# Reordered weight chunks, bias transfers and first passes, with softmax scaling shared by two engines, in a transformer of four layers

## The edit

The order of the first passes, the places of chunks in the plan, the place of the bias transfers (fifth chunk of a plan entry that now begins one chunk earlier), the steps of some fillers, the order of one split and one rotation, and who scales the probabilities in units with two blocks are changed:

```diff
 def first_passes(N):
     order = FIRST_SHORT if N == SEQ else FIRST
-    head = order[0:4]
-    return [(k, i, 0) for k, i in head] + [(k, i, 1) for k, i in head] + [(k, i, part) for k, i in order[4:] for part in range(2)]
-CHAIN = {..., "b2.0.nm": (1, 1, 1, 1, 0), "b2.1.nm": (1, 1, 1, 1, 0)}
+    head, second, third, rest = order[0:4], order[4:6], order[6:8], order[8:]
+    def whole(groups):
+        return [(k, i, part) for k, i in groups for part in range(2)]
+    return ([(k, i, 0) for k, i in head] + [(k, i, 1) for k, i in head] + [(k, i, 0) for k, i in third] + whole(second)
+            + [(k, i, 1) for k, i in third] + whole(rest))
+CHAIN = {..., "b2.0.nm": (1, 1, 1, 1, 1), "b2.1.nm": (1, 1, 1, 1, 1)}
@@ fillers
-        for i, at in enumerate((6, 6, 7, 8)):
+        for i, at in enumerate((6, 7, 8, 9)):
             out[at].append(("tanh", 0, i))
-        for i, at in enumerate((7, 7, 8, 9)):
+        for i, at in enumerate((7, 8, 9, 10)):
             out[at].append(("gate", 0, i))
-        for piece, at in enumerate((5, 6, 7, 8)):
+        for piece, at in enumerate((5, 6, 12, 13)):
             out[at].append(("part", 0, piece))
     if nm == "b2.1.att":
-        for piece, at in enumerate((4, 5, 7, 8)):
+        for piece, at in enumerate((6, 7, 16, 17)):
             out[at].append(("part", 1, piece))
@@ weight_plan
-        plan += between[0:2] + [(f"b2.{l}.in", 2, KD * 256)] + between[2:]
+        plan += between[0:3] + [(f"b2.{l}.in", 1, KD * 256)] + between[3:]
         if l == 0:
-            plan += [("b2.0.in", 3, KD * 256)]
+            plan += [("b2.0.in", 4, KD * 256)]
         else:
-            plan += [("b2.1.in", 6, KD * 256)] + between[0:3] + [("b2.1.in", 1, KD * 256)] + between[3:]
+            plan += [("b2.1.in", 7, KD * 256)] + between[0:3] + [("b2.1.in", 1, KD * 256)] + between[3:]
@@ TensorE, first_features
-                    if part == 0 and k == 0 and i == 2:
-                        late_mods(4)
-                    if part == 0 and k == 2 and i == 0:
+                    if (k, i, part) == (2, 0, 0):
                         late_mods(6)
@@ TensorE, hold and norm_mods
+                state["held"] = []
                 if nm in ("b2.0.nm", "b2.1.nm"):
-                    state["held"] = [state["c"] + 2, state["c"] + 3]
+                    state["held"] = [state["c"] + 3]
+                state["skipped"] = list(state["held"])
-                    if a and state["c"] in state["held"]:
-                        state["c"] += len(state["held"])
+                    while a and state["c"] in state["skipped"]:
+                        state["c"] += 1
@@ TensorE, first_pieces
-                        if part == 0 and k == 0 and i == 2:
-                            late_mods(4)
-                        if part == 0 and k == 2 and i == 0:
-                            late_mods(6)
+                        if (k, i, part) in ((2, 0, 0), (2, 2, 0)):
+                            late_mods(4 if i == 0 else 6)
@@ GpSimd, normalise
-                    for i in range(2):
+                    for i in range(G - 1, 2):
@@ VectorE, attention
-                        for i in range(2 if nm.startswith("b1") else 0):
+                        for i in range(2 if nm.startswith("b1") else G - 1):
@@ VectorE, layer 1
                 if i == 4:
+                    split_chunk(projections[8])
                     rope_pieces("b2.1.heads")
-                    split_chunk(projections[8])
```

More of the change, by code:

```diff
@@ L91, in first_passes @@
     order = FIRST_SHORT if N == SEQ else FIRST
-    head = order[0:4]
-    return [(k, i, 0) for k, i in head] + [(k, i, 1) for k, i in head] + [(k, i, part) for k, i in order[4:] for part in range(2)]
-CHAIN = {"b2.0.n1": (1, 0, 2, 0, 3), "b1.1": (1, 0, 1, 0, 2), "b2.1.n2": (1, 0, 1, 0, 2), "b2.0.nm": (1, 1, 1, 1, 0), "b2.1.nm": (1, 1, 1, 1, 0)}
+    head, second, third, rest = order[0:4], order[4:6], order[6:8], order[8:]
[3 more added lines that the diff above has]
+            + [(k, i, 1) for k, i in third] + whole(rest))
+CHAIN = {"b2.0.n1": (1, 0, 2, 0, 3), "b1.1": (1, 0, 1, 0, 2), "b2.1.n2": (1, 0, 1, 0, 2), "b2.0.nm": (1, 1, 1, 1, 1), "b2.1.nm": (1, 1, 1, 1, 1)}
 SECOND_AT = {"b2.1.n1": 3, "b2.1.n2": 1}
```

## What the kernel has to compute

```python
def trunk_layer(xl, xc, c, c_ctx, prm, even, ctx_out, ropes):
    mod_l = adaln(c[:, None, :], prm)           # silu(cond) @ mod_w + mod_b, split in 9
    mod_c = adaln(c_ctx[None, None, :], prm)
    def half_ffn(x, m, name):
        sh, sc, g = m
        h = modulate(rms_norm_2(x, prm[name + "_norm"]), sh, sc)
        return x + 0.5 * g * swiglu(h, prm[name + "_w_in"], prm[name + "_w_out"])
    xl = half_ffn(xl, mod_l[0:3], "ffn1")
    xc = half_ffn(xc, mod_c[0:3], "ffn1")
    hl = modulate(rms_norm_2(xl, prm["mix_norm"]), mod_l[3], mod_l[4])
    hc = modulate(rms_norm_2(xc, prm["mix_norm"]), mod_c[3], mod_c[4])
    ol, oc = mixer(hl, hc, prm, ctx_out, ropes)  # layer 0: latent attention and a convolution;
    xl = xl + mod_l[5] * ol                      # layer 1: grouped and neighbourhood attention
    xl = half_ffn(xl, mod_l[6:9], "ffn2")
    ...
def _attend(q, k, v):
    s = jnp.einsum('bqhgd,bkhd->bhgqk', q, k).astype(jnp.float32) * scale
    p = jax.nn.softmax(s, axis=-1).astype(v.dtype)
    return jnp.einsum('bhgqk,bkhd->bqhgd', p, v)
```

## Where the time went without the edit

| | |
|---|---|
| median of three runs | 2567.03 us (2561.31 to 2568.67) |
| the profiled execution | 2564.23 us, span 2562.5 us |
| TensorE busy | 2481.9 us, 97% |
| TensorE weight loads | 2090.1 us, 82% |
| VectorE busy | 1313.4 us, 51% |
| ScalarE busy | 998.5 us, 39% |
| GpSimd busy | 51.0 us, 2% |
| mean granted TensorE clock | 0.987 |

### Profiler output for the unedited kernel

How to read it: one execution, slowest core, us unless ns; L and a number is a source line. 1 busy time by engine, 2 the same in 40 slices (tenths; PEclk the granted TensorE clock), 3 DMA queues, 4 the chain that set the end, 5 groups by cost and what they waited for, 6 DMA issues and landing times.

```text
span 2562.5 us, 40838 instructions
## 1 busy us (share of the span) xinstructions
PE 2481.9 (97%) x16888; PEld 2090.1 (82%) x16888; DVE 1313.4 (51%) x2034; ACT 998.5 (39%) x1520; POOL 51.0 (2%) x72
## 2 busy tenths in 40 slices
PE   8999999999999999999999999999999999888999
PEld 7998899998978888775457888887888887757999
DVE  5478766488664334336564443334333333365654
ACT  5346444466552122252355221224222224256432
POOL 0000000000000000000030000000000000021000
PEclk9999999999999999999999999999999999899999
DMA  6546455444442322235713332233232232533553
GB/s 252 182 170 242 167 182 192 157 179 163 149 156 82 116 99 89 100 109 177 280 50 148 105 103 97 83 122 140 92 122 83 79 111 99 178 136 121 173 192 107
DMA packets 66422, 357.61 MB, mean 140 GB/s; under 512 B 15440, under 2 KB 20688, under 8 KB 30032
## 3 DMA queue, kind: packets, MB, share of 16 engines
q1 hardware_dynamic: 66256, 355.25, 39.2%
HBM read 350.80 MB, written 1.05 MB: 137 GB/s over the span
## 4 chain that ended last, share of the span: by engine, by line
PE 89%; DVE 4%; DMA 3%; ACT 1%; SPq 1%; issue 1%; POOL 0%; DVEq 0%; ACTq 0%; POOLq 0%
PE psum L1336 16%; PE psum L1337 15%; PE psum L1338 15%; PE psum L831 11%; PE psum L868 7%; PE psum L870 6%; PE psum L869 6%; PE psum L950 1%; PE psum L956 1%; PE psum L951 1%; PE psum L1221 1%; DMA wring<-in_w_mod 1%; PE psum L981 1%; PE psum L983 1%; PE psum L1371 1%; PE psum L982 1%
## 5 line engine op out<-in xcount | busy, mean ns | idle before, releaser
L1922 ACT ACTIVATE w_hi<-wring 128x1024 fp32r<-128x1024 f32 (+1 forms) x240 | 273.2, 1142 | 524.2 <-PE psum L1338 517.7
L2542 DVE TENSOR_TENSOR w_lo<-wring,w_hi 128x1024 fp32r<-128x1024 f32 (+1 forms) x240 | 318.5, 1329 | 301.7 <-ACT w_hi L1922 301.3
L1336 PE MATMUL psum<-h_hi,w_hi 128*128 128x512 f32 (+1 forms) x1280 | 464.4, 363 | 0.0
L1338 PE MATMUL psum<-h_hi,w_lo 128*128 128x512 f32 (+1 forms) x1280 | 464.0, 363 | 0.0
L1337 PE MATMUL psum<-h_lo,w_hi 128*128 128x512 f32 (+1 forms) x1280 | 464.0, 363 | 0.0
L868 PE MATMUL psum<-h_hi,w_hi 128*128 128x256 f32 (+1 forms) x1176 | 355.9, 303 | 19.9 <-DVE ring_lo L2394 18.5
L870 PE MATMUL psum<-h_hi,ring_lo 128*128 128x256 f32 (+1 forms) x1176 | 350.8, 298 | 0.0
L869 PE MATMUL psum<-h_lo,w_hi 128*128 128x256 f32 (+1 forms) x1176 | 350.3, 298 | 0.0
L2394 DVE TENSOR_TENSOR ring_lo<-wring,w_hi 128x1024 fp32r<-128x1024 f32 x208 | 246.9, 1222 | 173.7 <-ACT w_hi L1798 171.6
L1338 PEld LDWEIGHTS psum<-h_hi,w_lo 128*128 128x128 f32 x1280 | 241.6, 189 | 37.5
L1336 PEld LDWEIGHTS psum<-h_hi,w_hi 128*128 128x128 f32 x1280 | 241.6, 189 | 37.4
(11 more groups left out here) (216 smaller groups left out, 3551.6 us busy)
## 6 DMA issues: line engine op xcount, KB each, us to landing
wring<-in_w_b_ffn_in SPq DMA_DIRECT2D x80, 1024.0 KB, 4.9
wring<-in_w_mod SPq DMA_DIRECT2D x72, 1024.0 KB, 5.1
wring<-in_w_b_ffn_out SPq DMA_DIRECT2D x64, 704.0 KB, 4.0
wring<-in_w_b_merge SPq DMA_DIRECT2D x24, 1024.0 KB, 4.9
wring<-in_w_b_out SPq DMA_DIRECT2D x16, 1024.0 KB, 4.9
wring<-in_w_b_in SPq DMA_DIRECT2D x16, 1024.0 KB, 5.0
wring<-in_w_b_q SPq DMA_DIRECT2D x12, 1024.0 KB, 5.0
wring<-in_w_b_k SPq DMA_DIRECT2D x12, 1024.0 KB, 4.8
```

Of the source, the lines that this page charges most:

```text
L1336: nc.tensor.matmul(acc, wh[:, k, :], rhs_hi[k], start=(k == 0), stop=False)
L1338: return nc.tensor.matmul(acc, wl[:, k, :], rhs_hi[k], start=False, stop=(k == n - 1))
L1922: A(part_piece(w_hi, q, i), raw_piece(c, i), ACT.Copy).then_inc(weights_rounded, 1)
L2542: V.tensor_tensor(part_piece(w_lo, q, i), raw_piece(c, i), part_piece(w_hi, q, i).bitcast(F32), ALU.subtract).then_inc(weights_split, 1)
```

## Expected

TensorE was taken to bound the kernel, busy 2481.9 of 2562.5 us. The terms -7.6 - 10.5 - 4 - 1.5 - 1 - 1 + 4 = -21.6 us gave about 2545 us, 8 times in 10 between 2533 and 2559.

## Timing with the edit

Faster: a run takes 1.3% less time than it did.

The changed kernel takes 2531.74 us (median of four runs, 2531.43 to 2533.69) against 2565.11 us for the kernel before (four runs): a ratio of 0.9872, 95% interval 0.9855 to 0.9889.

The account below looks back on a forecast made before the run.

Parts of the forecast that it names:

- Bias transfers: Layer 1: transfers queued one chunk sooner, about 25 us earlier, end TensorE's wait behind VectorE's additions: minus 10.5 us.
- Third projection chunk: Both mixer norms: it takes a slot free some 15 us earlier, ending TensorE's waits of 3.9 and 3.7 us: minus 7.6 us.
- Second projection chunk: Both mixer norms: it waits for a released modulation slot and may come late: plus 2 us in each.
- Granted clock: Clock below full in the stretches the change reaches: 5.9 us on their busy time, 4 counted as an estimate.
- Context units: VectorE's share halves GpSimd's scaling, against 2.0 us of TensorE's waiting there: 1 us counted as gain.
- Split before the rotation: Splitting the last projection chunk before the rotation takes most of 1.5 us of waiting: minus 1.5 us.
- First passes: Later use of the second chunk in the first passes: 1 us counted as gain.

## Looking back

### Why the prediction had the direction right and the size wrong

The main cause of the 33.4 us is that TensorE no longer waits, directly or through ScalarE, for weight pieces that came late: 13.3 us by issuing the bias transfers one chunk sooner, 6.1 + 4.9 = 11.0 us by the place of the chunks in the two mixer norms, and 5.4 us by the later steps of the weight pieces in layer 1's attention (each the time between equal counts of matmuls in the traces before and after). Each was shown by putting that part back alone: the bias transfers, and the kernel takes 2542.12 us and the wait of 11.1 us is back; the order of the chunks, 2541.93 us with waits of 3.9 and 3.7 us; the steps in layer 1's attention, 2536.48 us with ScalarE waiting 3.7 us for a chunk; against 2531.74 us with all of the change. By these medians the three parts are worth 10.4, 10.2 and 4.7 us. The bias transfers moved alone in the kernel before gave 2551.06 us against 2568.24 us.

The forecast was 21.6 us, 2545 us. Point by point:

- **Bias transfers.** The prediction read a wait of 10.5 us behind VectorE's additions and counted it, with a share of the lower clock, some 12.4 us (10.5 and 1.9 of the 4 us that it gave the clock). Measured: 13.3 us, with the part put back and with the part alone. Right, a little too small.
- **Third projection chunk.** It counted waits of 3.9 and 3.7 us as removed; they went, and came back to the tenth with the old order. Right.
- **Second projection chunk.** Here a step failed: the prediction feared that this chunk, now behind a released slot, would come late and cost 2 us in each of the two norms. No wait of TensorE for it is in the trace, in either layer. In layer 0 the changed kernel issues the transfer at 1086.34 us, ScalarE rounds the first of its pieces at 1091.39 us and VectorE's split of it ends at 1093.71 us (1092.48 and 1.23); until then TensorE has the head of the first pass and three halves of modulation products to do, then two groups of matmuls on the first chunk, and it takes up the second chunk at 1094.76 us, 1.05 us after the split. So 4 us were charged that were never paid. The trace before has the time from issue to split: the third chunk there was issued at 1110.40 us and its first split ended at 1117.88 us, 7.5 us later, against 7.4 us here. Whether TensorE would have waited with the old order of the first passes stays open, as no run puts that order back.
- **Layer 1's attention.** The step that was missing: the prediction gave the moved steps of the weight pieces no term and no reason for leaving it out. ScalarE works in order, and at step 4 it stood 3.44 us before a weight chunk that had not landed, with the exponentials behind it. TensorE waited 2.8 us for one of these, had a mean clock of 0.86 in the 12 us around the end of that wait and behind it, and later waited 1.3 us for a copy by ScalarE. That was worth 5.4 us, the largest single miss. The trace before showed it: the chain of waits has the transfer of this chunk for 9.14 us, right ahead of ScalarE's exponentials.
- **Granted clock.** Of 5.9 us read from windows of the trace before, the prediction counted 4 as an estimate, without a reason. The three places of the first two points gave 24.3 us against 18.1 us of waits (3.9, 3.7 and 10.5), so 6.2 us came with the lower clock: this term was 2.2 us too small. The kernel before, in windows that begin where each of the three waits ends (busy time by engine, then granted clock, DMA share, GB/s):

```profile
1118.01:1122.92 4.91, 4.91 (x12) 3.85 (x13) 2.53 (x3) 4.04 (x6) 0.00 (x0) 0.50 0.86 360
2160.98:2163.98 3.00, 3.00 (x7) 2.42 (x8) 0.99 (x1) 2.75 (x5) 0.00 (x0) 0.50 1.00 423
2209.05:2215.18 6.13, 6.13 (x29) 6.13 (x30) 5.86 (x11) 0.53 (x1) 0.00 (x0) 0.50 0.44 187
```

  TensorE worked 14.0 us at 0.50, its lower level of 1.2 GHz; half of that, 7.0 us, is an estimate of what the full clock saves. That the prediction's 5.9 us came so near to 6.2 us is in part luck: its longest window, 2178 to 2210 us, averages the clock over the wait of 10.5 us too and ends before the clock rises.
- **Context units.** The prediction gave the shared scaling 1 us. With GpSimd alone put back the kernel took 2529.28 us, not slower, and layer 0's attention 75.7 instead of 76.7 us: nothing was gained. GpSimd's 2.20 to 2.99 us of scaling in a unit became 1.15 us, but VectorE paid 0.85 us more in each, and TensorE waited 2.1 us for VectorE where it had waited 2.0 us for GpSimd. Behind this one wait the mean clock was 0.57 for 4.0 us (1318.31 to 1322.31 us); with GpSimd alone it was 1.00 over the whole place. The Trainium skill, "GPSIMD Engine Reference", section "When to use GPSIMD", in its table on the choice of engine, says that GpSimd does an elementwise operation with one input at roughly line rate; the trace agrees only roughly: one scaling of 128x256 took some 0.57 us there (1.15 / 2) and 0.41 us on VectorE, so little speed was to be had by the move.
- **Layer 0's attention.** It became 3.4 us shorter, where the 1 us of the shared scaling had been counted and nothing for the later steps of its fillers. In the three traces with the old steps it took 79.4 to 80.1 us, and TensorE's longest wait for an exponential in it was 2.7 us; in the five with the new steps it took 75.7 to 78.5 us, and that wait was 1.3 us. So the traces point to the fillers; but the whole time with their old steps alone, 2531.57 us, does not show it, and what the steps are worth at the end stays open.
- **Split before the rotation.** The last projection chunk is now split before VectorE's rotation of the heads, for which 1.5 us were counted, TensorE's wait for that split. The wait is gone and the heads stage became 1.7 us shorter (19.3 to 17.6 us); it stayed at 19.4 us in the run in which only the bias transfers were moved. That part alone was not run.
- **First passes.** 1 us counted for the later use of the second chunk; all that lies outside the places named here (both mixer norms, the bias, layer 1's heads and both attentions) gave 2.0 us back in all, and executions differ by as much ahead of the trunk layers (the 2480th matmul began between 303.9 and 309.4 us in the profiled runs), so nothing of it can be claimed.

In sum, the places that were read from a wait came out at or above their waits. The trace gave 32.8 us, 11.2 us more than forecast: one stall charged against the change on fear (4 us), one in-order wait left uncounted (5.4 us), a clock share cut down without a reason (2.2 us), 2.4 us more in layer 0's attention and 0.2 us at the heads, less the 1 us counted for the first passes and the 2.0 us given back elsewhere.

### What to carry to other kernels

When a change moves a weight piece to another step, ask what its engine stands behind at the old step: an engine that works in order and meets a chunk that has not landed holds all its other work, and the wait shows under the releaser of that other work, not under the chunk. Before charging a new stall, lay the time from the issue of a transfer to the end of its split, which the trace before has for other chunks (7.5 us here), against what TensorE still has to do until then. A wait of TensorE costs more than its length when the granted clock falls with it: read the clock in a window that begins where the wait ends, and count what the work there loses.

### What the runs showed of the hardware

With the bias transfers put back TensorE waited 11.1 us, with a mean granted clock of 0.61; the next 4.90 us of work ran at 0.50, and the 12.36 us after that at 1.00. In the kernel before, waits of 3.9, 3.7 and 10.5 us were followed by 4.91, 3.00 and 6.13 us of work at 0.50, so in these four cases the loss behind a wait did not grow with its length. Without these waits the same work ran at 1.00 in the changed kernel. The Trainium skill, "TensorE: Matmul & The Clock Gate", section "What's actually happening", says that the throttled state is the default and that activity releases it; the traces agree in so far as the clock fell while TensorE waited and rose again only behind some us of work. One cost of this is that 18.1 us of removed waits came out as 24.3 us.

The 32 bias transfers of 64 KB each took 25.58 us of the queue's time in the changed kernel and 23.05 us before, and the weight chunk behind them was issued only after the last of them; behind the sixth chunk this delayed nothing that TensorE needed at that time (it was busy 21.00 of 21 us from 2169 to 2190 us).
